# Post-norm gain rows through device memory, and a new order of squares and splits, in a macaron layer kernel

**Profiler page.** How to read it: one execution, slowest core, us unless ns; L and a number is a source line. 1 busy time by engine, 2 the same in 40 slices (tenths; PEclk the granted TensorE clock), 3 DMA queues, 4 the chain that set the end, 5 groups by cost and what they waited for, 6 DMA issues and landing times. The chain is left out here.

```text
span 3162.0 us, 44410 instructions
## 1 busy us (share of the span) xinstructions
PE 3034.6 (96%) x18390; PEld 2509.1 (79%) x18390; DVE 1800.0 (57%) x1977; ACT 972.9 (31%) x1227; POOL 15.4 (0%) x19
## 2 busy tenths in 40 slices
PE   5899999999999999999899998999898999999997
PEld 3588888888888888888688897777687888888886
DVE  3337555575565656556554654666445665566665
ACT  3222222222222222222442354222244433444333
POOL 0000000000000000000000000000000000000000
PEclk9999999999999999999999999999899999999999
DMA  8825454453444756567423351000154555555653
GB/s 319 296 94 200 134 173 134 160 200 134 166 140 160 260 198 249 196 212 261 168 66 94 107 177 50 2 2 2 68 180 139 187 186 186 185 188 184 198 187 107
DMA packets 304309, 501.84 MB, mean 159 GB/s; under 512 B 7996, under 2 KB 227652, under 8 KB 288804
## 3 DMA queue, kind: packets, MB, share of 16 engines
q1 hardware_dynamic: 302624, 494.73, 46.1%
q0 software_dynamic: 704, 4.62, 0.4%
q10 hardware_dynamic: 836, 0.33, 0.0%
HBM read 497.55 MB, written 2.10 MB: 158 GB/s over the span
## 5 line engine op out<-in xcount | busy, mean ns | idle before, releaser
L1925 PE MATMUL ps<-xn,parts 128*128 128x512 f32 (+1 forms) x9008 | 1793.8, 361 | 6.0 <-DVE parts L1283 3.2
L1925 PEld LDWEIGHTS ps<-xn,parts 128*128 128x128 f32 x9008 | 1520.0, 189 | 278.9 <-issue 7.6
L1283 DVE TENSOR_TENSOR parts<-raw,parts 128x1024 fp32r<-128x1024 f32 x642 | 767.6, 1220 | 469.6 <-ACT parts L705 469.2
L705 ACT ACTIVATE parts<-raw 128x1024 fp32r<-128x1024 f32 x640 | 662.1, 1055 | 1084.9 <-PE ps L1925 885.6
L1925 PE MATMUL ps<-parts,h_parts 128*128 128x512 f32 x3168 | 732.2, 391 | 3.7 <-DVE h_f L1315 1.5
L1925 PEld LDWEIGHTS ps<-parts,h_parts 128*128 128x128 f32 x3168 | 590.9, 188 | 137.6 <-issue 8.9
L1303 DVE SCALAR_TENSOR_TENSOR macc<-raw,cs,macc 128x2048 f32<-128x2048 f32 x150 | 348.1, 2345 | 0.0
L1398 DVE TENSOR_TENSOR acc<-acc,ps 128x512 f32<-128x512 f32 x160 | 109.0, 687 | 197.9 <-PE ps L1925 197.7
L734 ACT ACTIVATE h_parts<-h_f 128x512 fp32r<-128x512 f32 (+1 forms) x42 | 35.2, 837 | 356.4 <-DVE h_f L1362 356.4
L1362 DVE TENSOR_TENSOR h_f<-silu_g,ps 128x1024 f32<-128x1024 f32 x20 | 24.4, 1221 | 146.5 <-PE ps L1925 146.5
L1925 PE MATMUL ps<-parts,xn 128*128 128x512 f32 x384 | 90.9, 398 | 2.9 <-DVE xn L1158 2.9
(11 more groups left out here) (221 smaller groups left out, 1303.7 us busy)
## 6 DMA issues: line engine op xcount, KB each, us to landing
raw<-in_w_mod SPq DMA_DIRECT2D x144, 1024.0 KB, 5.3
raw<-in_w_gate SPq DMA_DIRECT2D x88, 1024.0 KB, 5.1
raw<-in_w_up SPq DMA_DIRECT2D x88, 1024.0 KB, 5.1
raw<-in_w_down SPq DMA_DIRECT2D x88, 1024.0 KB, 5.2
raw<-in_w_in SPq DMA_DIRECT2D x41, 1024.0 KB, 5.3
raw<-in_w_out SPq DMA_DIRECT2D x16, 1024.0 KB, 5.2
x_in<-in_ctx SPq DMA_DIRECT2D x2, 1024.0 KB, 6.6
x_in<-in_x SPq DMA_DIRECT2D x2, 1024.0 KB, 12.1
```

The costliest lines, as they stand in the source:

```text
L705: nc.scalar.activation(parts[:, unit % PART_SLOTS, 0, :], raw[:, slot, b * UNIT:(b + 1) * UNIT], ACT.Copy).then_inc(hi_ready, 1)
L1283: nc.vector.tensor_tensor(parts[:, pslot, 1, :], raw[:, slot, b * UNIT:(b + 1) * UNIT], parts[:, pslot, 0, :].bitcast(F32), ALU.subtract)\
L1925: return nc.tensor.matmul(o, lhsT, rhs, start=start, stop=stop)
```

**Timings so far.**

| what | value |
|---|---|
| time, median of 3 | 3168.39 us (3167.18 to 3168.94) |
| the profiled execution: its time, its span | 3163.83 us, 3162.0 us |
| TensorE matmul (PE) | 3034.6 us busy, 96% |
| VectorE (DVE) | 1800.0 us, 57% |
| ScalarE (ACT) | 972.9 us, 31% |
| GpSimd (POOL) | 15.4 us |
| chain that ended last | PE 35%, of it 27% at the matmul helper L1925 |

**Task.**

```python
def rmsnorm(x, g):
    y = x * lax.rsqrt(jnp.mean(x * x, axis=-1, keepdims=True) + RMS_EPS)
    return y * g

def pre(x, mod, i, g):           # in front of each part
    return rmsnorm(x, g) * (1.0 + mod[3*i+1]) + mod[3*i]

def post(x, y, mod, i, g, res_w):  # behind each part
    return x + res_w * mod[3*i+2] * rmsnorm(y, g)

x   = post(x,   swiglu(pre(x,   mod_l, 0, g_pre[0]), ...), mod_l, 0, g_post[0], 0.5)   # 256 latent rows
ctx = post(ctx, swiglu(pre(ctx, mod_c, 0, g_pre[0]), ...), mod_c, 0, g_post[0], 0.5)   # 256 context rows
# mixer of both streams; only the latent rows go on
x = post(x, mixer_output(...), mod_l, 1, g_post[1], 1.0)
x = post(x, swiglu(pre(x, mod_l, 2, g_pre[2]), ...),   mod_l, 2, g_post[2], 0.5)
```

**Change tried.** Four things change. The gain rows no longer go over TensorE, PSUM and ScalarE: GpSimd's queue writes `post_g` to a row in device memory, and reads that row back to all 128 partitions. In the last rounds the squares and the scaling are issued before the split of units 18, 20 and 22 (unit 20 in the second FFN) and no longer after the odd splits, and what is left of the scaling stands partly ahead of the total of the squares. The clearing of `acc3` moves from the mixer to behind the output projection, as `gr_mid` lies in its place. TensorE turns two more tiles ahead of each unit that follows a norm.

```diff
+        gr_mid = sb("gr_mid", [P, D], R_ACC + 16384)
+        gain_rows = nc.dram_tensor("gain_rows", [4, D], F32, kind="Internal").ap()
...
-        GR_AT, YS_AT = (0, 8, 12), (0, 8, 12)
+        GR_AT, YS_AT = (32, 48, 64), (0, 8, 12)
...
# GpSimd
+            def gain_out(n, s, coefs_done):
+                pool.wait_ge(coef_ok, coefs_done)
+                pool.dma_start(gain_rows[n].rearrange("(k p) -> p k", p=P), post_g[:, s, :],
+                               allow_slow_non_contiguous=True).then_inc(row_out, 16)
+
+            def gain_in(n, dst):
+                pool.wait_ge(row_out, 16 * max(2, n + 1))
+                pool.dma_start(dst, gain_rows[n:n + 1, :].to_broadcast([P, D])).then_inc(gr_ok, 16)
+
+            gain_out(0, 0, 4)
+            gain_out(1, 1, 4)
             pool.wait_ge(units_done, PART_SLOTS + 2 * S_KV.weight - 8)
+            gain_in(0, gr[:, 0, :])
+            gain_in(1, gr[:, 1, :])
             for t in range(4):
                 src = (ctx if t < 2 else x)[0, (t % 2) * P:(t % 2 + 1) * P, :]
                 pool.dma_start(x_again[:, t, :], src).then_inc(x_re, 16)
...
-            pool.wait_ge(hs["vt_mm"], HEADS * PER["vt_mm"])
+            gain_out(2, 1, 6)
+            pool.wait_ge(hs["qk_mm"], HEADS)
+            gain_in(2, gr_mid[:])
+            pool.wait_ge(y_scaled, YS_AT[2])
             nc.gpsimd.memset(acc3[:], 0.0).then_inc(acc3_zero, 1)
+            gain_out(3, 1, 7)
+            gain_in(3, gr[:, 0, :])
...
# ScalarE: rows_out and its calls go; in ffn_round
+                    if sums is not None and u in ((18, 20, 22), (), (20,))[sums[0]]:
+                        for j in ((u - 18) // 2,) if sums[0] == 0 else (0, 1):
+                            last_squares(sums[0], N, G, sums[1], j)
                     if not (last and u >= 22) and not (early and u < 2):
                         split_hi(seg, i, j0 + u // 2 + 1, u % 2)
...
-                    if sums is not None and u >= 16:
-                        r, a = sums
-                        j, b = (u - 16) // 2, u % 2
-                        if b == 0:
-                            for s in range(N // SEQ):
-                                rows_out(j * (N // SEQ) + s, r, s, j)
-                        elif j > r // 2:
-                            last_squares(r, N, G, a, j - 1 - r // 2)
...
# VectorE, scale_rows
-                for s in range(tiles // 2):
-                    dve.wait_ge(gr_ok, GR_AT[r] + (tiles // 2) * j + s + 1)
+                for s in range(tiles // 2) if pairs is None else pairs:
+                    dve.wait_ge(gr_ok, GR_AT[r])
...
# VectorE, ffn_round
+                    if rows is not None and u in ((18, 20, 22), (), (20,))[rows]:
+                        for j in ((u - 18) // 2,) if rows == 0 else (0, 1):
+                            scale_rows(rows, N, a, j)
                     if not (last and u >= 22) and not (early and u < 2):
                         split_lo(seg, i, j0 + u // 2 + 1, u % 2)
...
-                        if rows == 0 and j:
-                            scale_rows(rows, N, a, j - 1)
-                        if rows == 2 and j > 1:
-                            scale_rows(rows, N, a, j - 2)
...
# VectorE, norms, and the end
+                if r == 0:
+                    scale_rows(0, TOK, a, 3, (0,))
                 total(st_y[:, 0:num, :], sum_y[:, 0:num], SQ_Y[r] + 4 * num)
                 if r == 0:
-                    scale_rows(0, TOK, a, 3)
+                    scale_rows(0, TOK, a, 3, (1,))
...
+            scale_rows(2, SEQ, acc3, 2)
             total(st_y[:, 0:2, :], sum_y[:, 0:2], SQ_Y[2] + 8)
-            scale_rows(2, SEQ, acc3, 2)
             scale_rows(2, SEQ, acc3, 3)
...
# TensorE: rows_of_gain and its calls go; in ffn_round and at the first projection
-                            turn(1, min(KT // 2, 2 * (2 * j + b + 1) + 4))
+                            turn(1, min(KT // 2, 2 * (2 * j + b + 1) + 6))
...
-                        turn(0, min(KT, 4 * (uu + 1) + 4))
+                        turn(0, min(KT, 4 * (uu + 1) + 6))
```

More of the change, by code:

```diff
@@ L377, in build_layer @@
         sq_ok, x_ok, rdiag_ok = sem("sq_ok"), sem("x_ok"), sem("rdiag_ok")
-        gr_mm, gr_ok = sem("gr_mm"), sem("gr_ok")
+        row_out, gr_ok = sem("row_out"), sem("gr_ok")
         coef_ok, y_scaled, ln_ok, acc3_zero = sem("coef_ok"), sem("y_scaled"), sem("ln_ok"), sem("acc3_zero")
@@ L706, in split_hi @@
                                      ACT.Copy).then_inc(hi_ready, 1)
[L708 to L712, removed]
             def square(n, src, column):
@@ L971, in _ @@
                     split_hi(S_OUT, q, u // 2 + 1, u % 2)
-                    if q == 0 and u >= 3 and u < 7:
-                        rows_out(u - 3, 1, 0, u - 3)
                 act.wait_ge(units_done, PART_SLOTS + 2 * S_OUT.weight + 8 * (q + 1))
@@ L1330, in first_round, with scale_rows @@
                                 .then_inc(down_added, 1)
-            def scale_rows(r, N, a, j):
+            def scale_rows(r, N, a, j, pairs=None):
                 tiles = N // P
                 cols = slice(512 * j, 512 * j + 512)
-                for s in range(tiles // 2):
-                    dve.wait_ge(gr_ok, GR_AT[r] + (tiles // 2) * j + s + 1)
+                for s in range(tiles // 2) if pairs is None else pairs:
+                    dve.wait_ge(gr_ok, GR_AT[r])
                     dve.wait_ge(sq_ok, SQ_Y[r] + tiles * j + 2 * s + 2)
@@ L1608, in _ @@
                 cols = slice(512 * q, 512 * q + 512)
-                dve.wait_ge(gr_ok, GR_AT[1] + q + 1)
+                dve.wait_ge(gr_ok, GR_AT[1])
                 dve.wait_ge(sq_ok, SQ_Y[1] + 2 * q + 2)
                 nc.vector.tensor_tensor(y2[:, :, cols], ps[:, 2 * (q % 2):2 * (q % 2) + 2, :],
-                                        gr[:, 0, cols].unsqueeze(1).to_broadcast([P, 2, 512]), ALU.mult)\
+                                        gr_mid[:, cols].unsqueeze(1).to_broadcast([P, 2, 512]), ALU.mult)\
                     .then_inc(y_scaled, 1)
@@ L2055, in wide_down @@
                 last.then_inc(units_done, 1)
[L2057 to L2066, removed]
             turned = [0, 0]
@@ L2095, in first_round, with ffn_round @@
                         down_unit(S_R0, 0, 4 + j, j, b, 0, TOK, h_parts, True)
-            def ffn_round(seg, i, G, N, a, hp, mods=None, row=None, j0=0, both=False, last_of=None, follow=None):
+            def ffn_round(seg, i, G, N, a, hp, mods=None, row=None, j0=0, both=False, follow=None):
                 for j in range(8):
@@ L2120, in ffn_round @@
                             down_unit(seg, i, j0 + 8 + j, j, b, G, N, hp)
[L2121 to L2125, removed]
                     if j == 0 and row is not None:
@@ L2171, in _ @@
                 ffn_round(S_A2, i, i + 7, TOK, xn, h_parts, i + 12, i + 5)
-            ffn_round(S_A2, S_A2.iters - 1, ROUNDS - 1, TOK, xn, h_parts, S_A2.iters + 11, S_A2.iters + 4, last_of=0)
+            ffn_round(S_A2, S_A2.iters - 1, ROUNDS - 1, TOK, xn, h_parts, S_A2.iters + 11, S_A2.iters + 4)
             pe.wait_ge(down_added, 1 + 16 * ROUNDS)
-            pe.wait_ge(gr_ok, 8)
             def norm_sums(h):
@@ L2234, in _ @@
                     last.then_inc(units_done, 1)
-                    if q == 0 and u < 4:
-                        rows_of_gain(u, 1, 1, u)
-            pe.wait_ge(gr_ok, GR_AT[1] + 4)
             pe.wait_ge(y_scaled, YS_AT[1] + 4)
@@ L2241, in _ @@
                 ffn_round(S_F2, i, i + ROUNDS, SEQ, xn2, h2_parts)
-            ffn_round(S_F2L, 0, 2 * ROUNDS - 1, SEQ, xn2, h2_parts, last_of=2)
+            ffn_round(S_F2L, 0, 2 * ROUNDS - 1, SEQ, xn2, h2_parts)
     return nc
```

**After the run.** The kernel needs nearly the same time, 0.3% less.

The changed kernel takes 3156.85 us (median of 8, 3153.04 to 3158.82) where the kernel before, run beside it, takes 3166.28 us (median of 8, 3163.78 to 3168.94). The ratio is 0.997, with a 95% interval of 0.9962 to 0.9979: faster by 9.4 us. The profiled execution has a span of 3154.9 us.

A forecast was written before the change was run, and what follows sets the result against it. The prediction took TensorE to bound the kernel where gain rows are made, with VectorE and ScalarE chains behind each FFN. Matmuls 13.3 us plus order 6.6 us, about 20, of which 19 kept, gave 3149 us, range 3144 to 3157.

The forecast's parts named there:

- lateness: Last round: writing 2048 single words and reading 1 MB back takes 85 us, the end waits 26 us; about 3175 us.
- The removed matmuls: TensorE without gain matmuls: 6.8 us in the first FFN, 3.2 in the second, as much in output projection; 13.3 us.
- The order: Chains behind the last unit of each FFN get shorter, and a wait for an add goes; together 6.6 us.
- adds that no longer stand behind a scaling: Behind the first FFN three adds had waited for a scaling, 1.6 us; at the end about 1.2 us.
- half a scaling moved ahead of the total twice: Half of the last scaling leaves the chain: 1.2 us behind the first FFN, 1.2 us at the end.
- a wait of 1.36 us: In the second FFN, a wait for an add should go as well, 1.36 us.
- The turns and the clearing of `acc3`: The two extra turns only trade places with a unit, and clearing acc3 late hides behind the norm: 0.

**Why the prediction was right in its direction and half wrong in its sum.**

**The main cause.** By the trace the change takes some 24 us out of TensorE's path at the three post-norms and gives 12.2 us of it back ahead of the first one, where two writes of gain rows to device memory, 4096 single words by their layout, hold up the loads of weights. What remains was measured as 9.4 us (ratio 0.997). With the same two writes in 64-byte runs the kernel took 3139.74 us, ratio 0.9924, a gain of some 24 us, and the half round with the stall (gate and up, last round of the first FFN) went from 99.25 us back to 87.04 us. That run scaled the first post-norm by channels in another order, with the same bytes and instructions, so it prices the stall and is not a finished kernel.

**The step that failed: the writes were given no price.** The prediction asked of them only that they land in time. For the last one it feared lateness, 85 us for the write and the reading back against 59 that there were. No run shows the 85: the write landed in about 12 us from its issue (3076.91 to 3088.67) and the row came back 9.4 us later, so that fear was empty. The two early ones had nearly 100 us until TensorE let GpSimd read them back, and were counted as free. But they share the DMA engines with the weight loads of a round that was drawing up to 327 GB/s. They were issued at 1428.62, and from 1426 to 1448 the traffic was 62 GB/s and not 270, though the busy share of the DMA engines was 0.84 and not 0.78. The load of `w_up`, issued on time, came 18.7 us later by ScalarE's wait (28.60 against 9.92); by the difference to TensorE's wait about 8 us of that were covered by loads running ahead, and TensorE stood for 10.40 us. Another 1.8 us went as it came back at a lower granted clock: 0.50, the lower of its two levels (1.2 and 2.4 GHz), for the first 2.75 us behind the wait, and 0.92 for the next 3. The kernel before, which has no wait there, held the higher level throughout, at a granted clock of 1.00.

There were signs to ask for a price: a busy DMA share of 0.78 over that half round leaves little room for anything long, and by the layout of the write the 16 values of a partition lie 128 words apart. On this the Trainium skill, DMA: Bandwidth & Descriptors, section Rules for kernel authors, says that a strided or non-contiguous last dimension becomes one descriptor per element. The runs agree as far as they go: with 16 neighbours in place of 16 strided words the stall of 10.40 us was gone. The same section of the Trainium skill advises to issue a DMA early and to wait for it late. Here the early issue in single words cost 12.2 us, because of what it was issued into, and the same early issue in 64-byte runs cost nothing that the trace shows.

**The dose confirms it.** With the second early write held back by 8 units, the two stalls were 1.18 and 1.58 us and the time 3150.23 us, ratio 0.9955. One write delayed `w_up` by 9.5 us and two by 18.7. The single write in the last round of the second FFN holds up the loads too, but it cost TensorE nothing: its 256 matmuls from 3075.10 on have no break. Between 3076 and 3090 the traffic was 37 GB/s, where the kernel before has 152 at a DMA share of 0.47; with that little traffic the loads there could come late.

**The removed matmuls: right, and a little too small.** I had 13.3 us, from the steps of 1.70 and 0.81 us that a block of gain matmuls sets the next unit back. With the gain rows sent through device memory and the old order and turns kept, the trace shows 8.6 us in the down half of the first FFN, 3.7 in the output projection and 5.0 in the second FFN, 17.3 together. Of the surplus of 4.0 us, 2.2 are idle time that went with the blocks: 0.62, 0.19 and 1.36 us of waits for adds stood between the units.

**The order: right at the end of the sum, wrong in its cause.** I gave the new order of squares, scaling and splits 6.6 us: adds that no longer stand behind a scaling, half a scaling moved ahead of the total twice, and a wait of 1.36 us. The chains did shorten, by 2.3 us at the first norm (18.10 to 15.80), by 2.6 behind the last unit (14.87 to 12.25), and the wait of 1.36 us went. But with the old order put back and the rows still through device memory, the first two were already 16.51 and 13.4 us, and the 1.36 us were gone. By the timelines the reason is that ScalarE's copies of the gain rows had stood between its splits, waiting for TensorE (7.77 us ahead of the last copies of the first FFN), so that VectorE's splits and adds ran late; no run took the copies away alone. What was left for the order is 0.7 us at the first norm and 1.1 behind the last unit, where half of the last scaling moves ahead of the total. With the turns that makes some 2.4 us by the trace, and the two ratios, 0.9982 and 0.9970, have intervals that overlap.

**The turns and the clearing of `acc3`: nearly right.** I said 0 for both the two extra tiles that TensorE turns ahead of a unit and the later clearing of the accumulator. The clearing took 3.51 us at 2385.60 and the wait at the second norm stayed at 10.78 us, against 10.77: hidden. The turns at the first norm took 1.4 us less, of which 0.6 went when the old turns and order were put back.

**In sum** the prediction of 19 us had parts that gained more, about 24 us, and lacked a cost of 12.2 us. The measured 3156.85 us lie just inside the upper edge of the range of 3144 to 3157 us, for a cause that the range was not drawn for: that it holds is luck, as the gain that was put too low made up for part of the cost that was left out. What stays open is why one word is so dear: by number of pieces alone, or also because neighbouring words of a row come from different partitions. That was not tried.

**What to carry to other kernels.**

A transfer is not free because it lands long before it is needed: ask what else the DMA engines carry in the stretch into which it is issued, and how many pieces it is cut into, not how many bytes it has. When an engine is relieved of work on the path, count also the copies and semaphores that hung on it, since they hold up the queues they stand in. And when a gain comes out at half, look ahead of the changed place too: the lost time stood some 60 us before the first instruction that had been sped up.

**What the runs showed of the hardware.**

A write of 2048 single words, 8 KB, from 128 partitions to device memory took 10.6 us from the end of its issue until GpSimd saw it land, about 5.2 ns a word over all the DMA engines. With two of them issued in the first 5.5 us of a stretch of 22 us, the core's traffic in it was 62 GB/s at a DMA share of 0.84, where it had been 270 GB/s at 0.78. Two writes of the same bytes, in 256 runs of 64 bytes together, left the traffic at 281 GB/s. The busy share of the DMA engines alone would not have shown the difference; the GB/s beside it did. Beside one such write in a calmer round, from 3076 to 3090, the traffic fell from 152 to 37 GB/s and TensorE lost nothing.
